# First stage of a hybrid RWKV-7 block: two weight blocks in the first token half, constants loaded in two parts, one skewing transfer for the bias

**Profile.** The page is one execution under the profiler, slowest core; times in us unless marked ns, Lnnn a source line. Parts: engine busy times, 40 slices in busy tenths (PEclk is TensorE's granted clock), DMA queues, the critical chain, the costliest instruction groups (busy, mean ns, idle before and its releaser), DMA issues. The chain is left out here.

```text
span 874.4 us, 20386 instructions; the slowest of 8 cores (864.9 to 874.4 us)
## 1 busy us (share of the span) xinstructions
PE 826.1 (94%) x8656; PEld 659.3 (75%) x8656; DVE 596.8 (68%) x1166; ACT 453.0 (52%) x676; POOL 119.3 (14%) x55
## 2 busy tenths in 40 slices
PE   3998999999999999999999999999998989989997
PEld 2777779769769868867976976874555877779975
DVE  3626687577679568577757867844565866479986
ACT  5634662555346355346345625625342446368875
POOL 1213212111211311311211031110041000000000
PEclk9999999999999999999999999999999989999999
DMA  8224212212212211230211211139872899269991
GB/s 271 70 96 146 91 49 93 67 40 86 81 58 86 76 62 28 99 95 28 87 56 58 85 51 55 38 118 321 294 227 79 236 347 326 87 210 315 332 358 51
DMA packets 38233, 117.05 MB, mean 134 GB/s; under 512 B 4064, under 2 KB 5232, under 8 KB 38144
## 3 DMA queue, kind: packets, MB, share of 16 engines
q1 hardware_dynamic: 33088, 106.31, 37.2%
q10 hardware_dynamic: 5056, 9.45, 3.7%
HBM read 115.17 MB, written 5.82 MB: 138 GB/s over the span
## 5 line engine op out<-in xcount | busy, mean ns | idle before, releaser
L881 PE MATMUL banks<-act_hi,w_hi 128*128 128x512 f32 (+1 forms) x513 | 197.7, 385 | 1.0 <-issue 0.6
L883 PE MATMUL banks<-act_hi,w_lo 128*128 128x512 f32 (+1 forms) x513 | 180.5, 352 | 0.0
L882 PE MATMUL banks<-act_lo,w_hi 128*128 128x512 f32 (+1 forms) x513 | 179.8, 350 | 0.0
L818 POOL TENSOR_TENSOR w_lo<-w_raw,w_hi 128x1024 fp32r<-128x1024 f32 x31 | 74.8, 2414 | 417.6 <-ACT w_hi L1146 417.6
L881 PEld LDWEIGHTS banks<-act_hi,w_hi 128*128 128x128 f32 x513 | 96.2, 188 | 29.6 <-issue 16.8
L883 PEld LDWEIGHTS banks<-act_hi,w_lo 128*128 128x128 f32 x513 | 96.3, 188 | 11.1
L882 PEld LDWEIGHTS banks<-act_lo,w_hi 128*128 128x128 f32 x513 | 96.6, 188 | 9.1 <-issue 1.9
L1519 DVE TENSOR_TENSOR lane_products<-a_lanes,inverse_lanes 128x126 f32<-128x126 f32 (+22 forms) x248 | 77.7, 313 | 5.4
L1398 DVE SCALAR_TENSOR_TENSOR state<-banks,chunk_decay,chunk_add 128x64 f32<-128x64 f32 x112 | 31.8, 283 | 70.7 <-PE banks L909 70.6
L1521 DVE TENSOR_TENSOR inverse_lanes<-inverse_lanes,lane_products 128x126 f32<-128x126 f32 (+22 forms) x248 | 63.7, 257 | 8.5
L268 PE MATMUL banks<-unit_hi,y_hi 128*128 128x352 f32 (+1 forms) x152 | 53.4, 351 | 8.2 <-DVE y_lo L1977 3.4
(11 more groups left out here) (326 smaller groups left out, 1705.1 us busy)
## 6 DMA issues: line engine op xcount, KB each, us to landing
w_raw<-in_wblocks SPq DMA_DIRECT2D x51, 512.0 KB, 3.8
ring<-in_units SPq DMA_DIRECT2D x28, 512.0 KB, 12.7
ring<-in_ffn_units SPq DMA_DIRECT2D x25, 352.0 KB, 7.7
ring<-in_mix_units SPq DMA_DIRECT2D x14, 512.0 KB, 12.1
tail_more_units<-in_ffn_units SPq DMA_DIRECT2D x15, 352.0 KB, 8.2
bias_scratch<-ext_scratch SPq DMA_DIRECT2D x8, 640.0 KB
bias<-bias_scratch ACTq DMA_DIRECT2D x8, 640.0 KB, 4.0
tail_more_units<-in_units SPq DMA_DIRECT2D x10, 512.0 KB, 15.9
```

The costliest lines, as they stand in the source:

```text
L818: tt(wlo[:, n % SPLITS], loaded(pool, *SPLIT_BLOCKS[n]), whi[:, n % SPLITS].bitcast(F32), ALU.subtract).then_inc(w_lo, 1)
L881: mm(to, whi[:, s, kt], e.hi[:, kt, cols], start=kt == 0, stop=False)
L882: mm(to, whi[:, s, kt], e.lo[:, kt, cols], start=False, stop=False)
L883: last = mm(to, wlo[:, s, kt], e.hi[:, kt, cols], start=False, stop=kt == KT - 1)
```

**Timings so far.**

| | before |
|---|---|
| time, median of 3 runs | 877.15 us (876.45 to 877.55) |
| profiled execution, its time | 876.24 us |
| span of its slowest core (core 2) | 874.4 us |
| spans of the eight cores | 864.9 to 874.4 us |
| granted TensorE clock, slowest core | 0.992 |
| TensorE busy | 826.1 us, 94% of the span |
| VectorE busy | 596.8 us, 68% |
| ScalarE busy | 453.0 us, 52% |
| GpSimd busy | 119.3 us, 14% |

**Reference program.**

```python
D_MODEL, SEQ, CHUNK, LEFT_CHUNKS, HEADS, HEAD_DIM = 1024, 1024, 64, 8, 16, 64
h = rms_norm(x, g_pre_mix)
proj = h @ w_in                       # r, k, v, three low-rank inputs, q, k, v of attention, two gates
...
y_a = rwkv7_time_mix(p_rwkv, ...)     # delta-rule recurrence, 16 heads of 64
y_b = chunk_attention(q, k, v, rel_bias)   # own chunk and 8 before it, a bias by clipped distance for each head
mixed = sigmoid(z_ga) * (y_a @ w_branch_a) + sigmoid(z_gb) * (y_b @ w_branch_b)
x = x + rms_norm(mixed @ w_out, g_post_mix)
x = x + rms_norm(memory_cross_attention(rms_norm(x, g_pre_cross), rms_norm(mem, g_mem), ...), g_post_cross)
x = x + rms_norm(swiglu_ffn(rms_norm(x, g_pre_ffn), w_ffn_in, w_ffn_out), g_post_ffn)

# inside rwkv7_time_mix: z = p + (token_shift(p) - p) * shift_mix; zw and za are the block "l0"
decay = exp(-exp(-softplus(-(decay_base + tanh(zw) @ decay_up)) - 0.5))
a = sigmoid(iclr_base + za @ iclr_up)
kk = heads(k * key_norm_scale); kk = kk * lax.rsqrt(maximum(sum(kk * kk), 1e-24))
k = k * (1.0 + (a - 1.0) * key_iclr_scale)

# inside chunk_attention
idx = minimum(dist, REL_CLIP) + (CHUNK - 1)
bias = rel_bias[:, idx]
```

**Patch.** The block order begins with `l0`, then `k`. In the norm stage both are multiplied with depth tiles 0 to 6 of the first token half, then with those of the second, and the mix stage adds depth tile 7 of both. Four PSUM banks instead of six take the transposes. The identity is loaded alone ahead of the parameters, and the other constants later on another queue. ScalarE takes the last four tiles' squares after it has evicted the first half. The third block (`v`) is split in the norm stage into a place of its own, and the low part of the second is made by VectorE instead of GpSimd. One transfer skews the bias of all 16 heads.

```diff
--- before.py
+++ after.py
...
 BLOCK_ORDER = [(name, i) for i in range(PAIRS) for name in PAIR_BLOCKS]
-BLOCK_ORDER[1:1] = [("l0", 0)]
+BLOCK_ORDER[0:0] = [("l0", 0)]
 BLOCK_ORDER += [("l1", PAIRS), ("l2", PAIRS)]
...
 RAWS, SPLITS = 2, 2
-EARLY_BLOCKS = 4
+EARLY_BLOCKS, NORM_SPLITS = 4, 3
...
 PE_NEXT.update({14 + n: [f"av{n}"] for n in range(4)})
-PE_UP_FIRST = {4: ["l0"], 6: ["up0"], 7: ["up1"], 8: ["kk"]}
+PE_UP_FIRST = {0: ["l0"], 6: ["up0"], 7: ["up1"], 8: ["kk"]}
 PE_MEMORY = {8: ["mT0", "mT1"], 9: ["l1"], 11: ["l2"], 13: ["gt"]}
...
         e.gate = e.h_own[:].rearrange("p k t -> p (k t)")[:, 0:D - NORMED]
+        e.first_v = [e.placed(n, [P, KT, P], rows + k * SEQ * 4, F32R) for k, n in enumerate(("first_v_hi", "first_v_lo"))]
         e.units = [e.ring[:, s] for s in range(RING)]
...
-def skew_bias(e, eng, i):
...
-    rows_of = bass.AP(tensor=e.ext_d.tensor, offset=2 * i * EXT + P - 1, ap=[[EXT, 2], [-1, P], [1, BAND]])
-    eng.dma_start(e.bias_d[2 * i:2 * i + 2], rows_of).then_inc(e.bias_out, 16)
+def skew_bias(e, eng):
...
+    rows_of = bass.AP(tensor=e.ext_d.tensor, offset=P - 1, ap=[[EXT, 2 * PAIRS], [-1, P], [1, BAND]])
+    eng.dma_start(e.bias_d, rows_of).then_inc(e.bias_out, 16)
...
             "par_in", "rel_in", "squared", "eps_made", "sd_made", "rs_made", "x_normed", "transposed", "hi_made", "lo_made", "ext_made")
-        free_banks = (0, 1, 2, 3, 6, 7)
-        bank = lambda g, kt: e.ps[free_banks[(g * KT + kt) % len(free_banks)]]
+        free_banks = (0, 1, 2, 3)
+        bank = lambda g, kt: e.ps[(g * KT + kt) % len(free_banks)]
         cols = lambda g: slice(g * HALF, (g + 1) * HALF)
...
             for i in range(NT):
-                if i == 4:
-                    sp.dma_start(e.w_raw[:, 0], d["wblocks"][0]).then_inc(e.w_in[0], 16)
                 sp.dma_start(xb[:, i], d["x_win"][i * P:(i + 1) * P, :]).then_inc(x_in[i], 16)
+                if i in (3, 4):
+                    sp.dma_start(e.w_raw[:, i - 3], d["wblocks"][i - 3]).then_inc(e.w_in[i - 3], 16)
             sp.dma_start(ext[:, 511:511 + REL], d["rel_rev"]).then_inc(rel_in, 16)
-            sp.dma_start(e.w_raw[:, 1], d["wblocks"][1]).then_inc(e.w_in[1], 16)
+            sp.dma_start(e.consts[:, P:], d["consts"][:, P:]).then_inc(e.const_in, 16)
             for b in range(RAWS, EARLY_BLOCKS):
...
-            skew_bias(e, sp, 0)
+            skew_bias(e, sp)
+            sp.wait_ge(e.const_in, 16)
...
         def _(act):
+            act.dma_start(e.ident, d["consts"][:, 0:P]).then_inc(par_in, 16)
+            act.dma_start(e.par[:], d["params"]).then_inc(par_in, 16)
             nc.scalar.preload_act_table_set(SQRT_SET)
-            act.dma_start(e.par[:], d["params"]).then_inc(par_in, 16)
-            act.dma_start(e.consts[:], d["consts"]).then_inc(e.const_in, 16)
...
             def high_of_block(b):
-                act.wait_ge(e.w_in[b], 16)
-                nc.scalar.activation(e.w_hi[:, b], e.w_raw[:, b], ACT.Copy).then_inc(e.w_high, 1)
+                act.wait_ge(e.w_in[b % RAWS], 16 * (b // RAWS + 1))
+                to = e.w_hi[:, b] if b < SPLITS else e.first_v[0]
+                nc.scalar.activation(to, e.w_raw[:, b % RAWS], ACT.Copy).then_inc(e.w_high, 1)
...
             high_of_block(0)
-            root(4)
-            act.wait_ge(par_in, 16)
-            high(0, range(2))
-            root(5)
-            high(0, range(2, 4))
-            root(6)
-            high(0, range(4, 5))
-            root(7)
-            high(0, range(5, KT))
+            act.wait_ge(par_in, 32)
+            high(0, range(KT))
             high_of_block(1)
-            high(1, range(KT))
+            for i in range(4, NT):
+                root(i)
+            high(1, range(4))
+            high_of_block(2)
+            high(1, range(4, KT))
...
             nc.vector.memset(eps[:], EPS).then_inc(eps_made, 1)
-            for i in range(5):
+            for i in range(4):
                 scaled(i)
-            vec.wait_ge(par_in, 16)
-            low(0, range(2))
-            scaled(5)
-            low(0, range(2, 4))
-            scaled(6)
-            low(0, range(4, 5))
-            scaled(7)
+            vec.wait_ge(par_in, 32)
+            low(0, range(KT))
+            vec.wait_ge(e.w_high, 2)
+            vec.wait_ge(e.w_low, 1)
+            nc.vector.tensor_tensor(e.w_lo[:, 1], e.w_raw[:, 1], e.w_hi[:, 1].bitcast(F32), ALU.subtract).then_inc(e.w_low, 1)
+            scaled(4)
             vec.wait_ge(rel_in, 16)
...
             nc.vector.memset(ext[:, 511 + REL:EXT], 0.0).then_inc(ext_made, 1)
-            low(0, range(5, KT))
+            for i in range(5, NT):
+                scaled(i)
             low(1, range(KT))
...
-            for b in range(SPLITS):
-                pool.wait_ge(e.w_high, b + 1)
-                nc.gpsimd.tensor_tensor(e.w_lo[:, b], e.w_raw[:, b], e.w_hi[:, b].bitcast(F32), ALU.subtract).then_inc(e.w_low, 1)
+            pool.wait_ge(e.w_high, 1)
+            nc.gpsimd.tensor_tensor(e.w_lo[:, 0], e.w_raw[:, 0], e.w_hi[:, 0].bitcast(F32), ALU.subtract).then_inc(e.w_low, 1)
+            pool.wait_ge(e.w_high, NORM_SPLITS)
+            pool.wait_ge(e.w_low, SPLITS)
+            nc.gpsimd.tensor_tensor(e.first_v[1], e.w_raw[:, 0], e.first_v[0].bitcast(F32), ALU.subtract).then_inc(e.w_low, 1)
...
-            def first_keys(g, kt):
+            def first_product(b, g, kt):
...
+                if kt == 0:
+                    pe.wait_ge(e.w_low, b + 1)
                 pe.wait_ge(lo_made, g * KT + kt + 1)
-                to = e.ps[4 + g]
-                nc.tensor.matmul(to, e.w_hi[:, 0, kt], e.hi[:, kt, cols(g)], start=kt == 0, stop=False)
-                nc.tensor.matmul(to, e.w_hi[:, 0, kt], e.lo[:, kt, cols(g)], start=False, stop=False)
-                nc.tensor.matmul(to, e.w_lo[:, 0, kt], e.hi[:, kt, cols(g)], start=False, stop=kt == KT - 1)
...
-            pe.wait_ge(e.const_in, 16)
-            for kt in range(KT):
+                to = e.ps[(6, 4)[b] + g]
+                nc.tensor.matmul(to, e.w_hi[:, b, kt], e.hi[:, kt, cols(g)], start=kt == 0, stop=False)
+                nc.tensor.matmul(to, e.w_hi[:, b, kt], e.lo[:, kt, cols(g)], start=False, stop=False)
+                nc.tensor.matmul(to, e.w_lo[:, b, kt], e.hi[:, kt, cols(g)], start=False, stop=False)
...
+            pe.wait_ge(par_in, 32)
+            for kt in range(4):
                 transpose_rows(0, kt)
-            pe.wait_ge(e.w_low, 1)
-            for kt in range(5):
-                first_keys(0, kt)
-            for kt in range(KT):
-                transpose_rows(1, kt)
-                if kt in (0, 1, 2):
-                    first_keys(0, 5 + kt)
-                if kt >= 2:
-                    first_keys(1, kt - 2)
-            first_keys(1, KT - 2)
+            for kt in range(KT - 1):
+                first_product(0, 0, kt)
+                if kt + 4 < KT:
+                    transpose_rows(0, kt + 4)
+            for kt in range(KT - 1):
+                first_product(1, 0, kt)
+            transpose_rows(1, 0)
+            transpose_rows(1, 1)
+            for kt in range(KT - 1):
+                if kt + 2 < KT:
+                    transpose_rows(1, kt + 2)
+                for b in range(2):
+                    first_product(b, 1, kt)
...
 ACT_NEXT = {3: ["k"], 4: ["bias"], 5: ["up0"], 6: ["up1", "sq"], 7: ["v"], 8: ["exps"], 9: ["root"], 11: ["ak"], 12: ["start", "r"], 13: ["am", "aq"], 15: ["split ak"], 17: ["av"]}
-ACT_FIRST = {**ACT_NEXT, 4: ["l0"], 5: [], 6: ["up0", "sq"], 7: ["up1", "v"], 8: ["bias"], 9: ["exps", "root"]}
+ACT_FIRST = {**ACT_NEXT, 0: ["l0"], 4: ["tanh"], 5: [], 6: ["up0", "sq"], 7: ["up1", "v"], 8: ["bias"], 9: ["exps", "root"]}
 ACT_MEMORY = {0: ["load"], 2: ["squares"], 3: ["root_of_mean"], 4: ["ga"], 5: ["scaled"], 8: ["gb", "mT0", "mT1"], 9: ["l1"], 11: ["l2"], 12: ["y square", "y root"], 13: ["gt"]}
...
 }
-VEC_FIRST = {4: ["l0", "shift k"], 7: ["scan0"], 8: ["scan1", "shift v", "kk"], **{slot: VEC_MIX[slot] for slot in range(11, 17)}}
+VEC_FIRST = {0: ["l0"], 4: ["shift k"], 7: ["scan0"], 8: ["scan1", "shift v", "kk"], **{slot: VEC_MIX[slot] for slot in range(11, 17)}}
 OF_SCAN = ("rk", "A", "B", "own", "blocks", "X32", "KE", "ownK", "ownQ", "QE", "H")
...
-SKEW_AT = 3
...
                 sp.dma_start(raw[:, b % RAWS], d["wblocks"][b]).then_inc(w_in[b % RAWS], 16)
-            i = b // len(PAIR_BLOCKS)
-            if b % len(PAIR_BLOCKS) == SKEW_AT and i + 1 < PAIRS:
-                sp.wait_ge(e.bias_out, 16 * (i + 1))
-                skew_bias(e, sp, i + 1)
         def row_of(n, cols):
...
-            if n < len(SPLIT_BLOCKS):
+            if NORM_SPLITS <= n < len(SPLIT_BLOCKS):
...
-        tt(e.h_own[:], e.hi[:, :, OWN - 1:].bitcast(F32), e.lo[:, :, OWN - 1:].bitcast(F32), ALU.add).then_inc(own_made, 1)
         for i in range(ITERATIONS):
             for slot in range(SLOTS):
+                if i == 0 and slot == 4:
```

(28 more changed lines are left out.)

**Outcome.** Change in run time: +0.71%.

The changed kernel takes 884.85 us, median of 4 runs, beside 876.8 us before, median of 4. The ratio is 1.0071, with a 95% interval of 1.0046 to 1.0096: slower, by about 6 us as the ratio has it (the two medians are 8 us apart). One of the four runs took 991.38 us with one die at a low granted clock, and the ratio, here and in each experiment, leaves such runs out, while the medians hold all of them; the other three took 883.29 to 885.75 us.

The account below looks back on a forecast made before the run. TensorE, busy for 94% of the span, was taken as the bound, so only its idle time or waits counted. Gains of 0.6 us at the start and 3.4 us at the skew summed to 4.0 us: 873.1 us, range 870.3 to 875.9.

Parts of the forecast that it names:

- The step that failed: Bias skew: one transfer for 16 heads spreads over all DMA queues and ends near 50 us, with none before the weights.
- the gain of 3.4 us: Before the query block: ScalarE's 4.2 us wait for the weight block goes, and with it TensorE's 3.4 us.
- the strongest way to the other side: Single transfer does not spread, fills queues until after 70 us; TensorE waits some 6 us more, 881 us; slower: chance 0.06.
- the one I named: First pair: the next weight block and the bias land later than before if the single transfer fills the queues.
- The norm stage: Start: products begin at about 17.6 us, not 21.88; 4.3 less 3.2 less about 0.5 leaves 0.6 us gained.
- two terms: Start: 4.3 us gained by the earlier first product; 3.2 us for 16 transposes moved behind it and about 0.5 lost.
- the second half to be late by 1 to 2 us: Norm stage: ScalarE takes the last four squares only after evicting the first half, delaying the second by 1 to 2 us.
- The wait behind the second pair's skew: Before the query block: ScalarE's 4.2 us wait for the weight block passes through exponentials and VectorE, costing TensorE 3.4 us.
- The later skews: Skews of later pairs: behind no wait of TensorE's, so their removal gives nothing.

**Why the prediction was wrong.**

**Main cause.** The single skewing transfer of all 16 heads costs about 9 us, and it alone turns a gain into a loss. With the skew put back as eight transfers and all else as in the change, the kernel took 874.71 us against 877.78 us before (0.9964); with the single transfer it has a ratio of 1.0071; and the old kernel with nothing changed but the single transfer took 888.17 us against 877.78 us (1.0123). The transfer moves 5.24 MB from DRAM to DRAM and lands 45.3 us after its issue, at 77.1 us (core 2). In that time the DMA engines are full, and the loads of the first pair come late: TensorE waits 5.4 to 8.4 us for a load of 64 KB (`lora_up`), 6.9 us in the mean, ScalarE up to 7.0 us for a weight block, and TensorE up to 5.2 us behind that. After the first of these waits TensorE runs on at 1.2 GHz for a while, where 128x512 matmuls follow each other every 0.43 us and not every 0.23 us; that costs another 2.3 us on the mean of eight cores. Together they are why the product that ends the first pair's `v` stage begins 8.8 us late.

**The step that failed.** I forecast that one transfer of 16 heads "should spread over all DMA queues where a pair used few, and end near 50 us". It did spread: the DMA share rose from about 0.1 to 1.0. What I took for granted without a row for it was that each engine would keep its pace. A pair's 0.66 MB in at most 16.7 us are 39 GB/s, or 20 GB/s for each of two engines; 5.24 MB in 45.3 us are 116 GB/s, or 7 GB/s for each of sixteen. Eight heads in one transfer took some 24 us, 109 GB/s, so eight engines already come near the common rate. The term was mis-sized by a factor of almost three in time (45 us instead of 16). With it fell the gain of 3.4 us that was to come from an early end of the transfer. What I had put down as the strongest way to the other side, 881 us, is near what happened: the queues were full until 77 us and TensorE waited some 6 us more in the first pair. There I had the transfer not spreading, and it did spread; the wait was for another load than the one I named; and the time was still 4 us longer.

The number of engines is as the Trainium skill has it ("DMA: Bandwidth & Descriptors", section "Why a DMA increments its semaphore by 16 and not by 1"): a transfer issued from SyncE runs on the largest number up to 16 that divides the slowest dimension of both its source and its destination. The traces agree, with a DMA share near 0.1 for 2 heads, 0.46 to 0.53 for 8 and 1.0 for 16.

**The norm stage: the sum near, its terms less so.** I forecast a gain of 0.6 us: 4.3 us from the earlier first product, less 3.2 us for the transposes moved behind it, less 0.5 us. With the eight transfers put back, the product that ends the first pair's `v` stage begins 0.94 us sooner than before (62.00 against 62.94 us, means of eight cores). There the first product began at 17.5 us in the mean, close to the 17.6 us I had, but before it had begun at 21.1 us in the mean and not at the 21.88 us of core 2. That is 3.6 us sooner, and 2.7 us of it were lost again where I had 3.7. So two terms were each too large by about 1 us or less, and that they cancelled is luck. I also expected the second half to be late by 1 to 2 us and took off only 0.5. No run separates the transposes from ScalarE's later squares.

**The wait behind the second pair's skew: right in its chain, wrong in what removes it.** I said that ScalarE's 4.2 us for the weight block pass on to TensorE as 3.4 us, and that the single transfer removes both. With the single transfer they were 7.0 and 5.2 us on the same core, and 3.7 and 2.6 us in the mean of eight, where they had been 3.2 and 2.3. They went with the eight transfers put back, to 0.2 to 0.7 us and 0.8 us, because the skews start sooner, the first at 30.0 us and not at 33.9 us and the second at 46.0 us and not at 50.2 us (means). That came from a part of the change that I had given no price: VectorE makes the low part of the second weight block by 26.0 us, GpSimd had made it by 29.9 us, and SyncE waits for it ahead of the bias table. So the traces read; no run changed that alone. I had also taken the 3.4 us of one core for the gain. The mean of eight cores was 2.3 us and 0.8 us remain, so 1.5 us were to be had. With the norm stage's 0.94 us that is 2.4 of the 2.7 us by which the second pair begins sooner (103.15 against 105.84 us).

**The later skews: right.** I said that their removal gives nothing. With the norm stage as changed, a kernel that skews one pair alone (0.9968, 0.9946 to 0.9990) is no faster than the one with eight transfers (0.9964, 0.9950 to 0.9978).

**The late load of 64 KB: not foreseen.** It goes through ScalarE's queue, and I looked at the order in SyncE's queue alone. Two things met here. Beside the transfer the load takes 14.9 us and not 5.4 us (means). And the change makes ScalarE stay longer in the norm stage, so that it issues the load at 46.5 us and not at 38.1 us, while TensorE is ready for it at 54.7 us as against 55.0 us. With the single transfer in the old kernel the load took as long and still landed 2.2 us before its use; the kernel was slow all the same, as ScalarE and TensorE then waited for the weight block. Loading `lora_up` ahead of the transfer in the changed kernel brought the end of the `v` stage forward by 9.2 us, but the kernel took 882.98 us against 877.78 us (1.0064), because TensorE then waited for the weight block too, which the same traffic holds up.

**What to carry to other kernels.**

When small transfers are merged into one, ask what the big one will share its engines with while it runs, on every queue and not only its own, and take its length from a rate that a trace shows for all engines together; a rate measured on two engines does not scale to sixteen. A slow transfer on few engines beside the main traffic can be the better one: it leaves the other engines to the loads that the next product needs. Where a change reorders an engine's work, compare for each load that this engine issues the time of its issue with the time at which it is wanted: here one load lost half of its room without any change to its own line. And moving one late load ahead shows only the next one, so judge by a point further on, such as the start of the next pair, and not by the wait that went.

**What the runs showed of the hardware.**

A DRAM-to-DRAM copy in rows of 2,560 bytes reached 39 GB/s on 2 engines (0.66 MB in at most 16.7 us from its issue, and 49 to 54 GB/s while it ran), about 109 GB/s on 8 (2.62 MB in some 24 us) and 116 GB/s on 16 (5.24 MB in 45.3 us), with all eight cores copying at once. The loads of token tiles that filled the DMA engines from 10 to 20 us moved 329 GB/s. Whether reading and writing the same DRAM or the other cores' copies set the limit was not tried. A load of 64 KB on another queue took 5.2 to 5.8 us beside the copy on 2 engines, 7.2 to 10.2 us beside the one on 8, and 13.5 to 16.4 us beside the one on 16.

A plain, contiguous source of the same size was quicker (31.5 to 36.5 us) but hurt the kernel more (888.49 us against 878.6 us): beside its packets of 65,536 bytes a 64 KB load on another queue took 17.1 to 21.5 us, beside packets of 2,560 bytes 13.5 to 16.4 us. On core 0, from 60 to 65 us, 16 packets of the copy start and 16 of the load, of 512 bytes each, and all but one of the load's other packets start only from 65.3 us, as the copy's last ones end. The Trainium skill ("DMA: Bandwidth & Descriptors", section "Queues, rings and completion order") says that an engine takes turns between queues a packet at a time. The packets and the landings agree with it, though the source differed in its addresses too, and no run separates the two.

After an idle time of 5.44 us on core 2 the granted clock was 0.71 in the window from 60 to 70 us. That is a second cost of such a wait, beyond its length: a stretch of work that took 7.96 us on every core of the kernel before took 10.2 us in the mean behind it.
